# A hybrid decoder layer on eight cores: evictions of the inverse's powers ahead of the scores' exponentials on ScalarE, the inverse's last sum ahead of a convolution on DVE

### Which function is being tuned?

```
m = where(strict, einsum('bhnid,bhnjd->bhnij', kb, k) * decay, 0)
tmat = triangular_solve(eye + m, eye)
u = tmat @ vb
w = tmat @ (kb * exp(gc))
... scan over chunks: v_new = u - w @ s; o = qd @ s + attn @ v_new; s = s * exp(gl) + kd^T @ v_new
```

### Which lines change?

On ScalarE, in each slot, the evictions of the powers 2, 3 and 4 move ahead of the exponentials of the scores 0, 1 and 2. On DVE, the last sum of the inverse, Q(5), moves ahead of `dve_wide(e, m, half, 7)`, which is the convolution of block 6 in slots with even b and of block 9 in slots with odd b. `dve_wide(e, m, half, 8)` is empty in even slots and the convolution of block 10 in odd ones. TensorE's and GpSimd's orders stay; no instruction is added or removed.

```diff
@@ act(e) @@
             act_wide(e, m, half, 4)
+            if b is not None:
+                act_power(e, b, 2)
             if a is not None:
                 act_score(e, a, 0)
-            if b is not None:
-                act_power(e, b, 2)
             act_wide(e, m, half, 5)
+            if b is not None:
+                act_power(e, b, 3)
             if a is not None:
                 act_score(e, a, 1)
-            if b is not None:
-                act_power(e, b, 3)
             act_wide(e, m, half, 6)
+            if b is not None:
+                act_power(e, b, 4)
             if a is not None:
                 act_score(e, a, 2)
             if b is not None:
-                act_power(e, b, 4)
                 act_kv(e, b)
             act_wide(e, m, half, 7)
@@ dve(e) @@
             if a is not None:
                 dve_score(e, a, 3)
+            if b is not None:
+                dve_Q(e, b, 5)
             dve_wide(e, m, half, 7)
-            if b is not None:
-                dve_Q(e, b, 5)
             dve_wide(e, m, half, 8)
             if b is not None:
                 dve_xm(e, b)
```

More of the change, by code:

```diff
@@ L1873, in act @@
             act_wide(e, m, half, 4)
+            if b is not None:
+                act_power(e, b, 2)
             if a is not None:
                 act_score(e, a, 0)
+            act_wide(e, m, half, 5)
             if b is not None:
-                act_power(e, b, 2)
-            act_wide(e, m, half, 5)
+                act_power(e, b, 3)
             if a is not None:
                 act_score(e, a, 1)
+            act_wide(e, m, half, 6)
             if b is not None:
-                act_power(e, b, 3)
-            act_wide(e, m, half, 6)
+                act_power(e, b, 4)
             if a is not None:
@@ L1951, in dve @@
                 dve_score(e, a, 3)
-            dve_wide(e, m, half, 7)
             if b is not None:
                 dve_Q(e, b, 5)
+            dve_wide(e, m, half, 7)
             dve_wide(e, m, half, 8)
```

### What does the profiler show before the change?

How to read it: one execution, slowest core, us unless ns; L and a number is a source line. 1 busy time by engine, 2 the same in 40 slices (tenths; PEclk the granted TensorE clock), 3 DMA queues, 4 the chain that set the end, 5 groups by cost and what they waited for, 6 DMA issues and landing times.

```text
span 1799.1 us, 31442 instructions; the slowest of 8 cores (1782.4 to 1799.1 us)
## 1 busy us (share of the span) xinstructions
PE 1047.1 (58%) x9847; PEld 684.4 (38%) x9921; DVE 830.4 (46%) x1920; ACT 745.8 (41%) x1565; POOL 559.6 (31%) x587
## 2 busy tenths in 40 slices
PE   0155268777777777776867286650756567776000
PEld 0123046555556555555555154440322223333000
DVE  1214466565656565656553256655112112112687
ACT  1131065656565555555554143320422224344333
POOL 3133132323232232323211124444211113232587
PEclk9955589888888888888876698875978978799555
DMA  8913499665766555654573452213799999954565
GB/s 152 229 18 94 105 106 121 81 83 71 84 72 78 68 67 65 73 70 63 67 57 5 103 188 71 71 45 105 243 330 322 334 319 323 323 207 140 190 218 171
DMA packets 98512, 249.03 MB, mean 138 GB/s; under 512 B 38334, under 2 KB 47592, under 8 KB 90768
## 3 DMA queue, kind: packets, MB, share of 16 engines
q0 software_dynamic: 51360, 115.80, 38.9%
q1 hardware_dynamic: 46992, 131.22, 23.7%
HBM read 283.66 MB, written 104.16 MB: 216 GB/s over the span
## 4 chain that ended last, share of the span: by engine, by line
PE 25%; DMA 23%; DVE 18%; issue 14%; ACT 12%; POOL 4%; DVEq 1%; ACTq 1%; POOLq 1%; SPq 0%; another core or an unknown queue 0%; PEldq 0%
DMA y_buf<-ys 11%; DVE cb L1500 3%; DMA wb_early<-w_pack,idxw 3%; DMA rb<-y_buf,y_row 3%; PE pf L2523 3%; PE pb L1045 2%; PE pf L2137 2%; POOL tbl L2374 2%; DMA w_st<-w_in 1%; PE pf L1111 1%; PE pf L1158 1%; DMA w_out_bf<-w_out 1%; PE pf L1253 1%; DMA mix_all<-w_pack,idxw 1%; ACT cb L1313 1%
## 5 line engine op out<-in xcount | busy, mean ns | idle before, releaser
L1500 DVE SCALAR_TENSOR_TENSOR cb<-gT,cw,cb 128x256 f32<-128x256 f32 x288 | 169.7, 591 | 99.2 <-ACT cb L1313 77.7
L1045 PE MATMUL pb<-xT,w_in_bf 128*128 128x256 bf16 x768 | 114.1, 299 | 8.3 <-issue 6.6
L2626 DVE TENSOR_TENSOR hh<-pf,sg 128x256 bf16<-128x256 f32 x64 | 27.2, 425 | 193.1 <-ACT sg L2559 159.3
L2523 PE MATMUL pf<-wb_early,xTu 128*128 128x512 bf16 x312 | 87.3, 430 | 47.8 <-DMA wb_early<-w_pack 32.1
L2137 PE MATMUL pf<-w_out_bf,mixT 128*128 128x512 bf16 (+1 forms) x258 | 69.3, 419 | 65.6 <-ACT mv L2176 29.1
L2633 DVE COPY ys<-pf 128x512 f32<-128x512 f32 x64 | 44.0, 687 | 122.9 <-DMA y_buf<-ys 113.6
L2565 ACT COPY ys<-pf 128x512 f32<-128x512 f32 x64 | 37.5, 585 | 142.0 <-DMA y_buf<-ys 132.8
L1045 PEld LDWEIGHTS pb<-xT,w_in_bf 128*128 128x128 bf16 x768 | 75.2, 106 | 33.7 <-issue 19.8
L1158 PE MATMUL pf<-PT 64*64 64x64 f32 x1024 | 49.2, 240 | 61.4 <-ACT PT L1407 58.2
L2541 ACT COPY xTu<-pb 128x1024 bf16<-128x1024 bf16 x64 | 65.2, 1021 | 39.1 <-PE pb L2487 38.8
L2523 PE MATMUL pf<-mix_all,xTu 128*128 128x512 bf16 x200 | 61.3, 462 | 26.3 <-DMA mix_all<-w_pack 17.8
(11 more groups left out here) (536 smaller groups left out, 2992.9 us busy)
## 6 DMA issues: line engine op xcount, KB each, us to landing
y_buf<-ys SPq DMA_DIRECT2D x64, 512.0 KB
wb_early<-w_pack SPq DMA_DIRECT2D x20, 1536.0 KB, 23.8
mix_all<-w_pack SPq DMA_DIRECT2D x12, 1536.0 KB, 23.2
w_pack<-w_gate POOLq DMA_DIRECT2D x32, 512.0 KB, 20.6
w_pack<-w_up POOLq DMA_DIRECT2D x32, 512.0 KB, 24.4
w_pack<-w_down POOLq DMA_DIRECT2D x32, 512.0 KB, 26.9
w_st<-w_in SPq DMA_DIRECT2D x8, 1412.0 KB, 13.3
xf<-x_p SPq DMA_DIRECT2D x16, 512.0 KB, 3.7
```

Source lines behind the costliest of these rows:

```text
L1045: ins = t.matmul(W[c % 2][:, 0:ST], lhsT=k.w_in_bf[:, kc, 768 + c * 128:768 + (c + 1) * 128], rhs=xT[m % 2][:, kc, :], start=kc == 0, stop ...
L1500: v.scalar_tensor_tensor(out=cb[:, c, :], in0=gT[:, c, j:j + ST], scalar=k.cw[:, j, c:c + 1], in1=cb[:, c, :], op0=ALU.mult, op1=ALU.add). ...
L2523: ins = t.matmul(gu[u % 2][:], lhsT=xT[u % 2][:, kc, :], rhs=W[:, :, kc, :], start=kc == 0, stop=kc == 7)
```

### What were the times without the change?

| | us |
|---|---|
| median of the 3 runs | 1811.8 |
| lowest and highest of them | 1802.46 and 1813.31 |
| profiled execution, its time | 1800.74 |
| profiled execution, span of its slowest core | 1799.1 |
| spans of the 8 cores | 1782.4 to 1799.1 |

### What was expected?

Each mixer slot was taken as bound by the chain convolution, last sum, merge product, T11, second merge product. Terms 16.8 + 9.1 + 2.4 + 2 = 30.3 us, say 30, off the median 1811.8 gave 1781 us; range 1766 to 1807.

### Faster or slower?

The edit saved 1.6% of the run time.

The changed kernel takes 1776.2 us (median of 4 runs, 1772.9 to 1787.5), beside 1807.1 us for the kernel before: a ratio of 0.984, 95% interval 0.980 to 0.988. Its profiled execution took 1772.9 us, its slowest core is now core 2. On the chip of the later experiments the same kernel gave 0.984 again.

The account below looks back on a forecast made before the run.

Parts of the forecast that it names:

- Odd slots: DVE, seven slots with convolutions 9 and 10: early sum frees ScalarE's cast and eviction; 2.4 us each, 16.8 us.
- Even slots: DVE, seven slots with convolution 6: the wait ahead of Xm goes; 1.3 us each, 9.1 us.
- ScalarE's share: Even slots: TensorE's wait for an eviction ahead of the next power goes; 0.4 us in six slots, 2.4 us.
- ScalarE, odd slots: No ScalarE gap from first exponential to convolution 9's eviction, so swaps within end at the same time: nothing gained.
- Slot 14: ScalarE, no wide work: the eviction goes ahead of the load it waited behind; 2 us.
- The sum: Whole prompt mixer: 16.8 + 9.1 + 2.4 + 2 = 30.3 us gained, say 30.
- ScalarE's terms: Evictions ahead of exponentials: 2.4 us over six even slots and 2 us in slot 14.
- DVE's terms: Last sum ahead of the convolution: 16.8 us over odd slots and 9.1 us over even slots.
- The clock: Rival: joined TensorE wait of some 4.4 us (odd slots) keeps later work at half speed; 26 us slower, 1838; chance 0.06.
- Half of it, by a late product: Rival: DVE's moved sum waits for TensorE's product, convolution queued behind; about 0.7 us a slot lost, time 1792; chance 0.18.
- Fixed: From Xm to the second merge product: 2.13 us (sink's exponential, copy PTs, T11) that move along whole.

Follow-up runs that it names:

- the two kernels with one kind of slot: DVE's part of the change in odd slots only, or in even slots only, ScalarE's order as before, against the kernel before: ratio 0.989 (odd), 0.995 (even).

### Why was the prediction right, and where it missed?

**Odd slots.** Forecast 2.4 us each, 16.8 in all. The changed kernel's are 2.48 us shorter, as much as the stretch from the scores' end to Xm on DVE (2.4); with DVE's part in them alone 2.80. The step that carried it, the eviction of block 10 queued behind the cast that waits for the sum, is shown by the two kernels with one kind of slot.

**Even slots.** Forecast 1.3 from DVE and 0.4 from ScalarE, 1.7 together. Measured 1.70 for both, and 1.30 with DVE's part in even slots alone. That 1.3 came out so well is in part luck. The wait ahead of Xm went as forecast (1.2 us on average over all cores), but two effects that the sum left out cancel: the moved sum waits 0.5 us on average for its product, and convolution 6 does not keep its length. It starts later against GpSimd's products and takes 0.5 us less (3.5 to 3.0 on average; in slot 8, 3.69 to 3.28). ScalarE's share does not stand so well: with DVE's part alone the even slots are as short (44.10) as with both (44.34), so the 0.4 is not seen beside DVE's part, and alone it is 0.2.

**ScalarE, odd slots.** Forecast nothing; alone 0.5 us, with DVE's part nothing (47.30 and 47.27). The reason was not that nothing waited. Before, TensorE waited on average 1.3 us in an odd slot and 0.7 in an even one for the moved evictions, and these waits are gone. Set beside DVE's part alone, the changed kernel has more idle time of TensorE for which the profile shows no releaser (gaps over 0.1 us): 1.4 us instead of 0.5 in odd slots, 1.6 instead of 0.9 in even ones (1.2 and 1.5 in a second profile of it). That takes back most of what the waits gave; what holds TensorE there stays open.

**Slot 14.** Forecast 2 us less; measured 0.3 more, with 40.2 to 48.7 us on single cores before and 40.4 to 47.9 after. This term failed. It took the eviction's delay on ScalarE, 2.2 us, for the slot's gain. TensorE's waits for the moved evictions in this slot were 1.7 us on average over the 8 cores and are 0.35 now, so 1.3 went; TensorE's idle time with no releaser grew there from 2.2 to 4.5 us. On core 2 after the change, ahead of powers in slot 14:
```profile
929.05 0.48 PE L1158 MATMUL pf<-PT 64*64 64x64 f32 x4 [2.82 <-ACT PT L1407]
933.83 0.91 PE L1158 MATMUL pf<-PT 64*64 64x64 f32 x12 [4.29 <-issue]
```
The first row waits for the first eviction, which was not moved. The waits for the moved ones are gone here, and a wait of 4.29 us stands in the same power for which the profile shows no releaser. The three kernels with DVE's part and ScalarE's old order have 47.9 to 48.5 us in this slot, the two with ScalarE's part 44.1 and 44.5, the kernel before 43.8. But those three have the orders of the kernel before in this slot, as the sum has no convolution to pass there, and the cores of one profile lie 5 to 11 us apart. So these differences can't be put down to either part, and where they come from stays open.

**The sum.** 7 x 2.48 + 6 x 1.70 - 0.3 = 27.3 us over the slots after the first, against 30.3; the mixer's medians say 25.5. The time fell by 0.016 of 1807, some 29 us. DVE's part alone gives as much (0.983), so the 4.4 us of ScalarE's terms are not seen in it, though the intervals are too wide to exclude them. DVE's terms carried the forecast, and that the total comes so near is in part luck.

**The clock.** The rival on the slower side expected the joined wait to be paid in the work behind it. The wait came about: in odd slots 3.8 us on average over the 8 cores and 5.4 at most, against the estimate of 4.4. But in the 13 us behind the second merge product TensorE was at the low level for 4.9 us before and 5.1 after (means of 14 slots on 8 cores), 0.2 us more, where the rival needs a loss of 2.2 us in each slot. In the 8 us ahead of it the low level fell from 4.1 to 1.2 us. The Trainium skill's rule that such waits bring the engine down ("TensorE: Matmul & The Clock Gate", "HAM oscillation — how this bites in real kernels") agrees with the fall in slot 5; that a longer wait in the same place would be worse is not what these slots show, since there was a fall before the second merge product already.

**Half of it, by a late product.** In slot 5 the sum waited 0.35 us for its product, in slot 8 not at all. Over all cores and slots 0 to 13 it waited 0.4 us on average, and over 1 us in 21 of 112, up to 3.4. So this rival's mechanism exists, though not in most slots. In odd slots it costs little, as DVE used to stand idle for 1.0 us on average ahead of convolution 9 anyway; in even slots the shorter convolution 6 makes up for it.

**"Fixed".** The 2.13 us behind Xm moved along as forecast and were not fixed: they were T11 queued on ScalarE behind the sink's exponential, which waits for DVE, and the copy PTs. In slot 5 of the changed kernel that exponential starts at 538.30, the copy at 538.44 and T11 at 539.35. Moving T11 brought the second merge product 1.4 us closer to Xm; the slots became shorter by 0.8 us (odd) and 1.6 us (even).

### What carries over to other kernels?

When a moved instruction has another engine's instruction waiting for it, read what is queued behind that waiter: here the odd slots' gain was mostly the eviction behind ScalarE's cast, and the sum's own 0.41 us the least of it. After a wait is gone, look at once at what is queued ahead of the next late operand; swapping two calls there gave another 0.9 per cent. And a reorder that lifts one product without lifting the copy behind it moves only the point where the slot is measured.

### What did the runs show of the hardware?

TensorE spent less time at the low level, which was not forecast. Between the first and the fourteenth second merge product it was there for 195 of 624 us before and 150 of 597 after (means of the 8 cores). Most of the difference lies in the 8 us ahead of the second merge products. With the sum early, most first merge products run before the clock falls: their median duration in a slot is over 290 ns, where 218 is that of the high clock, in 60 of 112 slots before, in 92 with ScalarE's part alone and in 5 after the change. In these slots this product is off the path now, so what it gives the time can't be read from it.
